# Row sums of an attention softmax: from VectorE adds to ones products on four column strips of TensorE

**Trace summary.** How to read it: one execution, slowest core, us unless ns; L and a number is a source line. 1 busy time by engine, 2 the same in 40 slices (tenths; PEclk the granted TensorE clock), 3 DMA queues, 4 the chain that set the end, 5 groups by cost and what they waited for, 6 DMA issues and landing times.

```text
span 1698.3 us, 22578 instructions; the slowest of 8 cores (1692.3 to 1698.3 us)
## 1 busy us (share of the span) xinstructions
PE 1101.1 (65%) x5973; PEld 572.1 (34%) x6060; DVE 952.5 (56%) x1560; ACT 964.3 (57%) x1668; POOL 89.8 (5%) x144
## 2 busy tenths in 40 slices
PE   0254556454786743898674478887764488988775
PEld 0243445322443321444332242333332243333332
DVE  5476777546662326477332557777223657777632
ACT  0465577542583434388444437887444258988644
POOL 1023233300000000000000000000000000000000
PEclk9967677665887866899796789998886589999888
DMA  2556554010241110000012000000111000000011
GB/s 68 159 188 222 185 180 141 17 48 0 77 147 57 43 62 1 1 1 1 32 57 74 1 1 1 1 1 25 35 41 62 1 1 1 1 1 1 32 41 40
DMA packets 27148, 87.05 MB, mean 51 GB/s; under 512 B 4464, under 2 KB 7792, under 8 KB 27024
## 3 DMA queue, kind: packets, MB, share of 16 engines
q1 hardware_dynamic: 27024, 85.61, 15.1%
HBM read 77.21 MB, written 8.39 MB: 50 GB/s over the span
## 4 chain that ended last, share of the span: by engine, by line
DVE 31%; PE 27%; ACT 19%; issue 14%; DMA 6%; DVEq 1%; ACTq 1%; SPq 1%; POOL 0%; POOLq 0%
PE bk L382 24%; DVE racc L352 15%; ACT pt L349 5%; DMA xt<-x_kv 3%; PE bk L389 3%; ACT gt L349 2%; DMA xo<-x_own 2%; ACT e L349 2%; DVEq L157 1%; DVE ssqkn L379 1%; ACT sjk L349 1%; ACT x1b L349 1%; DVE sq L352 1%; ACT sj L349 1%; ACT sqj L349 1%
## 5 line engine op out<-in xcount | busy, mean ns | idle before, releaser
L349 ACT ACTIVATE pt<-bk,zerob,rstdk 128x512 bf16<-128x512 f32 (+3 forms) x640 | 432.5, 716 | 67.5 <-PE bk L382 22.9
L352 DVE TENSOR_TENSOR racc<-racc,pt 128x512 f32<-128x512 f32 (+3 forms) x624 | 380.6, 610 | 114.2 <-DVE racc L352 59.0
L382 PE MATMUL bk<-pt,Vp 128*128 128x512 bf16 (+3 forms) x629 | 221.5, 352 | 56.6 <-ACT pt L349 46.3
L382 PE MATMUL bk<-QrT,KrT 128*128 128x512 bf16 (+3 forms) x634 | 230.4, 363 | 1.7 <-issue 0.8
L382 PE MATMUL bk<-QpT,KcT 128*128 128x512 bf16 (+3 forms) x621 | 224.5, 362 | 4.9 <-ACT rbc L349 3.7
L382 PEld LDWEIGHTS bk<-pt,Vp 128*128 128x128 bf16 x640 | 62.4, 97 | 232.4 <-issue 224.6
L382 PE MATMUL bk<-xTh,w_own 128*128 128x260 bf16 (+1 forms) x768 | 122.1, 324 | 5.8 <-ACT ccs L367 4.2
L382 PEld LDWEIGHTS bk<-xTh,w_own 128*128 128x128 bf16 x768 | 78.6, 103 | 48.9 <-issue 9.0
L382 PE MATMUL bk<-w_o,idb 128*128 128x512 bf16 x244 | 87.7, 519 | 2.0 <-issue 1.8
L349 ACT ACTIVATE sqj<-xt 128x1024 bf16<-128x1024 f32 x64 | 67.3, 1052 | 34.4 <-DMA xt<-x_kv 30.9
L382 PEld LDWEIGHTS bk<-QrT,KrT 128*128 128x128 bf16 x640 | 63.7, 100 | 65.6 <-issue 9.8
(11 more groups left out here) (189 smaller groups left out, 1662.5 us busy)
## 6 DMA issues: line engine op xcount, KB each, us to landing
xt<-x_kv SPq DMA_DIRECT2D x64, 512.0 KB, 4.8
xo<-x_own SPq DMA_DIRECT2D x16, 512.0 KB, 4.3
xr<-x_own SPq DMA_DIRECT2D x16, 512.0 KB, 4.2
out_own<-outst SPq DMA_DIRECT2D x16, 512.0 KB, 3.0
wst<-w_in SPq DMA_DIRECT2D x8, 752.0 KB, 6.3
wst_b<-w_in SPq DMA_DIRECT2D x8, 752.0 KB, 5.4
wst<-w_o SPq DMA_DIRECT2D x8, 512.0 KB, 4.1
wst<-w_plg SPq DMA_DIRECT2D x8, 512.0 KB, 4.0
```

The lines of the kernel that those rows point to most:

```text
L349: return S.op("act", lambda e: e.activation(**kw), reads, writes, sig)
L352: return S.op(eng, lambda e: e.tensor_tensor(out=out_, in0=in0, in1=in1, op=op), reads, writes)
L382: return S.op("pe", lambda e: e.matmul(out_, lhsT=lhsT, rhs=rhs, start=start, stop=stop), reads, writes, sig)
```

**Timings so far.**

| what | before |
|---|---|
| median of 3 runs | 1700.28 us |
| span of the profiled execution, slowest core | 1698.3 us (cores 1692.3 to 1698.3) |
| TensorE matmuls busy | 1101.1 us (65%) |
| VectorE busy | 952.5 us (56%) |
| ScalarE busy | 964.3 us (57%) |
| chain that ended last, by engine | DVE 31%, PE 27%, ACT 19%, issue 14% |
| chain, `racc` adds on VectorE | 15% |
| chain, `pt` exponentials on ScalarE | 5% |

**Reference program.**

```python
s = jnp.einsum('bqhd,bkhd->bhqk', qb, k, preferred_element_type=jnp.float32) * scale
mask = k_pos[None, :] <= q_pos[:, None]
s = jnp.where(mask[None, None], s, NEG_INF)
pr = jax.nn.softmax(s, axis=-1).astype(v.dtype)
return jnp.einsum('bhqk,bkhd->bqhd', pr, v)
```

**Change tried.** The adds into `racc` are gone. After every fourth key block TensorE multiplies the last four `pt` buffers with a block of ones, 128 keys by 32 columns, the first into partitions 0 to 31 of bank 7, the second into 32 to 63, and so on, and accumulates there through the head. At the end of a head VectorE copies this bank, times 1/32, to an SBUF tile, which the four products with a column of ones then sum over its partitions as before. The ring of `pt` grows from six to eight buffers. The exponential no longer names a bias tile.

```diff
-        NPT = 6
+        NPT = 8
...
-        racc = [A("racc0", [128, 512], F32), A("racc1", [128, 512], F32)]
+        rs_sb = [A("rs_sb0", [128, 512], F32), A("rs_sb1", [128, 512], F32)]
...
-                mm(bk[6].h[:, s_ * 4 + hh:s_ * 4 + hh + 1], racc[hh % 2][:, s_ * 128:(s_ + 1) * 128], ones_f[:],
-                   True, True, [racc[hh % 2], ones_f], [bk[6]], sig=(s_ == 3))
+                mm(bk[6].h[:, s_ * 4 + hh:s_ * 4 + hh + 1], rs_sb[hh % 2][:, s_ * 128:(s_ + 1) * 128], ones_f[:],
+                   True, True, [rs_sb[hh % 2], ones_f], [bk[6]], sig=(s_ == 3))
...
-            rc = racc[h % 2]
...
-                act(ptb[:, c0:512], ps.h[:, c0:512], AF.Exp, [ps, zerob], [ptb], scale=rstdk[:, kb, h:h + 1],
-                    bias=zerob[:])
-                if kb == 0:
-                    cp("dve", rc[:], ptb[:], [ptb], [rc])
-                else:
-                    tt("dve", rc[:, c0:512], rc[:, c0:512], ptb[:, c0:512], ALU.add, [rc, ptb], [rc])
+                act(ptb[:, c0:512], ps.h[:, c0:512], AF.Exp, [ps], [ptb], scale=rstdk[:, kb, h:h + 1])
                 mm(po.h[:, c0:512], Vp[:, kb, :], ptb[:, c0:512], kb == 0, kb == nk - 1, [ptb], [po],
                    sig=(kb == nk - 1))
+                if kb % 4 == 3:
+                    for j in range(4):
+                        pj = pt[(it - 3 + j) % NPT]
+                        mm(bk[7].h[32 * j:32 * j + 32, c0:512], ones_bf[:, 0:32], pj[:, c0:512], kb == 3, kb == nk - 1,
+                           [ones_bf, pj], [bk[7]], sig=(j == 3))
+                if kb == nk - 1:
+                    ts("dve", rs_sb[h % 2][:], bk[7].h[:, :], 1.0 / 32, None, ALU.mult, None, [bk[7]], [rs_sb[h % 2]])
```

**Estimate beforehand.** The prediction took TensorE as the new limit at 0.80 us a block; 30 to 74 us on full blocks, 18 on narrow ones and 8 at pass ends made 56 to 100, taken as 65: 1635 us, range 1600 to 1700.

**After the run.** New time over old: 0.9722, so faster.

The changed kernel takes 1654.01 us, the median of 4 runs, against 1700.71 us before in the same comparison: a ratio of 0.9722, 95% interval 0.9702 to 0.9741, or 46.7 us less. Some executions of any of these kernels run with a lower granted clock on the cores of one die and take some per cent longer; the ratios leave them out, the medians count them. The profiled execution has a span of 1654.0 us on its slowest core.

What follows compares the result with a forecast made beforehand.

Steps and rivals of the forecast that it cites:

- What limited attention before: In attention's full blocks, VectorE's chained adds set the step: 0.69 us each plus 0.17 us waiting, 0.866 us a block.
- Side by side, and TensorE the new limit: Four ones products on separate strips cost one product, 0.215 us; TensorE then limits at about 0.80 us a block.
- The price of changing the shape: Around each group's ones products, emptying the array costs 0.17 us per shape change, 0.33 us in all, plus 0.1 for weights.
- The narrow blocks: The 192 narrow key blocks lose a VectorE step holding them back, about 0.1 us each, some 18 us.
- The end of a pass: At four pass ends TensorE no longer waits 2.29 us for VectorE's backlog, about 8 us gained.
- The bias operand: Leaving the bias tile out of the exponential counts as nothing, since its length does not end the step.
- The way to the other side: Strips run in turn: 0.94 us a block, 34 us more on full blocks; 1715 us, chance of slower 0.11.

**Why the prediction was right in direction and where its terms missed.**

**The main cause.** The kernel went from 1700.71 to 1654.01 us chiefly because the four ones products run side by side on four strips of the array. That let TensorE take over the row sums for 0.43 us per four key blocks, and the step of a full block fell from VectorE's 0.866 us to TensorE's 0.757 us. With the four products put on one strip the kernel took 1740.53 us; with ones 128 columns wide, which need no change of shape but run in turn, 1704.28 us. In both VectorE was as free as in the changed kernel, so freeing it alone was worth nothing. The shorter exponential has a share too: with the bias tile named again and the strips kept, attention on one core took 33.4 us less than before, and without the tile 43.8 us less.

**What limited attention before: right.** The prediction said that VectorE's chained adds, 0.69 us and 0.17 us of waiting for their own predecessor, set the step. With the adds kept and the exponential shortened and given eight buffers, the kernel took 1698.61 us, ratio 0.9982 (0.9955 to 1.0009).

**Side by side, and TensorE the new limit: right.** The prediction took four strips at the price of one product, 0.215 us. The trace has 0.33 us from the first of the four to the next product, and with all four on one strip 0.97 us, of which the last of them alone takes 0.32 us. The three further products cost about 0.01 us on strips of their own and 0.65 us on one strip. ScalarE now waits for TensorE 0.40 us in each group of four.

**The price of changing the shape: mis-sized.** The prediction allowed 0.33 us for emptying the array twice and 0.1 us for weights, 3.2 us for a group and 0.80 us a block, so 30 us over the 448 full blocks. The two changes cost 0.09 and 0.12 us, 0.21 us in all, and the group takes 3.03 us. The steady step fell by 0.109 us, which would be 49 us over the 448. The whole recorded latency of a product, less its step, was a bad stand-in for the wait at a change of shape. The Trainium skill, page "TensorEngine Tiling (Array Packing)", section "Tiling Modes", says that a change of tiling mode drains the engine, while one of tile does not. The trace agrees: the distance ahead of the ones is 0.31 us with narrow ones, on four strips or on one, and 0.22 us with wide ones.

**The narrow blocks, the turn between heads and TensorE's other work: where the sum failed.** The prediction had the 192 narrow blocks gain 18 us, about 0.1 us each, and had no term for the turn from one head to the next or for what else TensorE does in a head. This is where passes m=1 to m=3 of core 6 changed, in us. Before, the stretches run from one start of VectorE's adds to another, as these set the pace; after, from one start of ScalarE's exponentials to another, and a turn is the idle time of ScalarE between two heads:

| stretch | before | changed | difference |
|---|---|---|---|
| 432 full blocks | 373.1 | 334.5 | -38.6 |
| 144 narrow blocks | 84.3 | 78.9 | -5.4 |
| 9 turns between heads | 0 | 11.0 | +11.0 |
| start and end of the 3 passes | 14.3 | 10.3 | -4.0 |
| sum | 471.7 | 434.7 | -37.0 |

The steady step alone would give 432 x 0.109 = 47 us, and 38.6 us arrived. Most of what is missing can be read from TensorE's timeline. When the next head has begun, products with a column of ones sum the last head's tile over its partitions:

```profile
1468.32 0.38 PE L382 MATMUL bk<-pt,Vp 128*128 128x512 bf16 x1
1468.53 0.95 PE L382 MATMUL bk<-ones_f,rs_sb 128*128 128x1 f32 x8
1469.34 0.38 PE L382 MATMUL bk<-QpT,KcT 128*128 128x512 bf16 x1
...
1470.09 0.69 ACT L349 ACTIVATE pt<-bk,rstdk 128x512 bf16<-128x512 f32 x1 [0.77 <-PE bk L382]
```

They hold the next product back by 0.81 us, and ScalarE waits 0.77 us behind them: with nine such heads in these passes, 7.3 us. The kernel before had the same products, and VectorE's adds went on at 0.86 us beside them:

```profile
1552.25 0.94 PE L382 MATMUL bk<-ones_f,racc 128*128 128x1 f32 x8
```

No run took these products out, so their share is read from the traces and not tested. The narrow blocks did gain, but 0.04 us each and not 0.1. The turn went the other way. VectorE had a backlog of buffers there and worked it off across the turn, so ScalarE's wait for the next head's first scores cost nothing in these passes. With the backlog gone that wait, 1.22 us, is in the path. Issuing those first two score blocks before the old head ends took the changed kernel to 1642.79 us, while the kernel before stayed at 1698.57 us (ratio 0.9993, 0.9972 to 1.0014); in passes m=1 to m=3 it brought 10.1 us and 1.0 us. This pair shows that the new exposure of the turn took back 9 to 10 us of the gain there.

**The end of a pass: mis-sized.** The prediction gave 8 us to the four pass ends, where TensorE waited 2.29 us for VectorE's backlog. It still waits 1.03 us there for the copy of the row sums. From the start of the last head's output copy to the copy of the row sums went from 4.21 to 3.12 us in the last pass, so about 1.1 us a pass.

**The bias operand: put at nothing, and it cost 13 to 16 us.** The prediction counted it as nothing, as the exponential's length is not what ends the step. For the kernel as it was this holds. Once the adds are gone it does not: with the bias tile named again the full groups kept 3.03 us, but attention grew by 10.4 us in the trace of core 6, at head starts, on narrow blocks and in the first pass, where the exponential is not hidden. The profiled execution took 1666.0 us. In all four executions the slowest of cores 0 to 3, whose granted clock was 0.83 throughout, took 1664.0 to 1666.6 us, against 1647.8 to 1653.7 us without the tile. What this price has beyond the growth of attention was not traced further.

The predicted total of 1635 us was 19 us too low; a gain of 65 us was said and 47 came. That the time still fell inside the stated range owes something to errors that offset one another: the changes of shape were priced too high and the bias tile too low, while the turns and TensorE's other work were left out and the narrow blocks and pass ends priced too high. The way to the other side, the strips running in turn, was put at 1715 us. Its own terms, 34 us on the full blocks and as much on the narrow ones, add up to 1768 us; with all four products on one strip the kernel took 1740.5 us.

**What to carry to other kernels.**

A reduction moved from VectorE to TensorE pays only if the step on TensorE ends below the old one. Write down the new step with the products' distances before making the change: here 12 x 0.215 + 0.215 + 0.21 us against 4 x 0.866 us, and with ones run in turn there was nothing to win. Add what else the new limit does in a round of the loop, here 0.81 us a head for the sums over partitions. When the slow engine that had a backlog is taken off the path, look at each turn of a loop where the others waited behind it, and issue the next round's first work early. Operands that cost time on a hidden engine come into view at the same moment.

**What the runs showed of the hardware.**

- Four products of 32 columns by 512, each on its own column strip and all into one bank, were followed by the next product 0.33 us after the first of them started; on one strip it was 0.97 us. All 640 were busy for 58.8 us in union.
- A change of the array's shape from 128 by 128 to 128 by 32 and back cost 0.21 us: with narrow ones 0.31 us ahead of them and 0.33 us behind, with wide ones 0.22 us ahead and 0.216 us a product.
- Naming a bias tile made the exponential of 128 by 512 longer by 0.09 us: 779 ns median over all 640 against 687. The Trainium skill, page "ScalarE: Activation LUTs", section "What ACT_TABLE_LOAD costs", puts each per-partition pointer operand at about 93 ns; the trace agrees. Where ScalarE waits for nobody, the distance between two exponentials grows as much: the first two of a head in the last pass are 0.585 and 0.570 us apart without the tile and 0.677 and 0.664 us with it. Later ones follow TensorE's products without the tile, at 0.65 us.
